# Norm and turn of a segment's x moved into the selection ahead, decay products and mixing loads moved, gathers held to three under way

## The edit

Six things are altered. (1) x of the next segment is loaded at `h_done` of the block ahead, into another part of the work buffer; its squares, its root and its scaling stand at the points "top" of that block, ScalarE does the scaling and all copies of the turned x, and TensorE turns it at "top" 1. The first two weights are loaded there too. (2) The decay products stand at the second chunk of the projection, in another PSUM bank. (3) The loads of the delta net's inputs are issued behind chunk 28 of the projection, before its last stores; the waits for the stores stand in `mixing`. (4) The gate is loaded apart, with a semaphore of its own. (5) Gather n of each ring waits until gather n-3 of the same ring has landed. (6) The weights of the points and the points allowed to take a turn of the PEER weights differ at the projection's end and start.

```diff
+UNDER_WAY = 3
...
-                yield ("p", segment_before(b), n), 5.0 if n < NCH else 1.5, None if token_turn_pending(n) else 1
+                yield ("p", segment_before(b), n), 5.0 if n < NCH else 2.5, None if n < 4 or token_turn_pending(n) else 1
...
-        x_seg = work[:, A0:A0 + SEG * D].rearrange("p (n d) -> p n d", n=SEG)
-        x_scratch = work[:, A0 + SEG * D:A0 + (SEG + 1) * D]
+        x_seg = work[:, 2048:2048 + SEG * D].rearrange("p (n d) -> p n d", n=SEG)
+        x_scratch = work[:, 0:D]
...
             def x_loads(g):
                 if g:
-                    sp.wait_ge(idx_ready, SEG * g)
+                    sp.wait_ge(h_done, SEG * g)
...
             def w_load(g, j):
...
+                elif j == ahead - 1:
+                    sp.wait_ge(x_turned, SEG * (g + 1))
+                elif g:
+                    sp.wait_ge(best_shifted, SEG * g)
...
-                sp.wait_ge(ab_done, g + 1)
-                for p in range(SEG):
-                    sp.dma_start(d_ab[b0 + p], ab_out[:, 8 * p:8 * p + 8]).then_inc(ab_stored, 16)
+                    if n == 5:
+                        sp.wait_ge(ab_done, g + 1)
+                        ...
+                    if n == Z0 + 4:
+                        sp.wait_ge(projected, NCH * (g + 1))
+                        for q in range(4):
+                            sp.wait_ge(o_stored[q], 16 * (stores_before(NCH, q) * g + stores_before(Z0, q)))
+                        for q in range(2):
+                            sp.wait_ge(tok_stored[q], 16 * (TOKS // 2) * (g + 1))
+                        sp.wait_ge(ab_stored, 16 * SEG * (g + 1))
+                        gdn_loads(b0)
...
             def gather_u(n):
...
+                if n >= UNDER_WAY:
+                    m = n - UNDER_WAY
+                    pool.wait_ge(u_landed[m % RU], 16 * (m // RU + 1))
...
             def gather_v(n):
...
+                if n >= UNDER_WAY:
+                    v_wait(pool, n - UNDER_WAY)
...
@@ ScalarE, in mixing @@
-                for q in range(4):
-                    at("top", q)
+                g = segment_before(b + 1) if b + 1 < NB else None
+                if g is not None:
+                    x_squares(g)
+                at("top", 0)
+                if g is not None:
+                    x_seeds(g)
+                at("top", 1)
+                if g is not None:
+                    x_scale(g)
+                at("top", 2)
+                if g is not None:
+                    x_copies(g)
+                at("top", 3)
...
@@ VectorE @@
-                v.tensor_scalar(x_seg[:, n, :], x_seg[:, n, :], r8[:, n:n + 1], -0.5, ALU.mult, ALU.mult).then_inc(x_scaled, 1)
+                v.tensor_scalar(r8, r8, -0.5, None, ALU.mult).then_inc(x_meaned, 1)
...
+                    if n == 2:
+                        ab_first(g)
+                    if n == 4:
+                        ab_second(g)
...
-                dve.wait_ge(gdn_landed, 96 * (b + 1))
+                dve.wait_ge(gdn_landed, 80 * (b + 1))
...
+                    if g_next is not None:
+                        (x_mean, x_root)[q](g_next)
                     at("top", 1 + q)
...
@@ TensorE, in mixing @@
                     at("top", q)
+                    if q == 1 and g is not None:
+                        pe.wait_ge(sc_copied, 4 * b + 4)
+                        x_turns(g)
+                    if q == 2 and g is not None:
+                        pe.wait_ge(xT_act, SEG * (g + 1))
```

More of the change, by code:

```diff
@@ L66, in norm_count @@
     return number("gs", n)
+Z0 = min(n for n in range(NCH) if CH[n][0] == "z")
 def needs_tokens(n):
@@ L261, in hybrid_layer_kernel @@
         xT = work[:, 0:KC * ST].rearrange("p (k t) -> p k t", k=KC)
-        w_slots = [work[:, 2048 * (1 + n):2048 * (2 + n)].rearrange("p (k c) -> p k c", k=KC) for n in range(PW)]
+        w_work = [work[:, 2048 * n:2048 * (n + 1)].rearrange("p (k c) -> p k c", k=KC) for n in (2, 1)]
         v_flat = v_ring[:, :, :].rearrange("p s d -> p (s d)")
-        w_first = w_slots + [v_flat[:, 2048 * n:2048 * (n + 1)].rearrange("p (k c) -> p k c", k=KC) for n in range(PW_FIRST - PW)]
+        w_v = [v_flat[:, 2048 * n:2048 * (n + 1)].rearrange("p (k c) -> p k c", k=KC) for n in range(PW_FIRST - PW)]
+        w_slots = [w_work[0], *w_v, w_work[1]]
         A0 = 6144
@@ L283, in hybrid_layer_kernel @@
         tr_bank = bank(ox, 1)[:, 0:ST]
-        ab_bank = bank(zz, 0)[:, 0:16]
+        ab_bank = bank(ox, 1)[:, 0:16]
         AB = A0 + 21 * ST + 2 * 264
@@ L287, in hybrid_layer_kernel @@
         ab_y = work[:, AB + 32:AB + 40]
+        ab3 = ab_bank.rearrange("p (b c) -> p b c", b=SEG)
+        ab_y3, ab_e3 = ab_y.rearrange("p (b c) -> p b c", b=SEG), ab_e[:, 8:16].rearrange("p (b c) -> p b c", b=SEG)
+        ab_o3 = ab_out.rearrange("p (b c) -> p b c", b=SEG)
         u_flat = u_ring[:, :, :].rearrange("p s d -> p (s d)")
@@ L353, in hybrid_layer_kernel @@
         x_squared, x_meaned, x_seeded, x_scaled = sem("x_squared"), sem("x_meaned"), sem("x_seeded"), sem("x_scaled")
-        x_turned, xT_act, xT_dve = sem("x_turned"), sem("xT_act"), sem("xT_dve")
+        x_turned, xT_act, gates_done = sem("x_turned"), sem("xT_act"), sem("gates_done")
         w_landed = [sem(f"w_landed{n}") for n in range(PW_FIRST)]
@@ L368, in hybrid_layer_kernel @@
         wq_landed, wout_early, wout_late = sem("wq_landed"), sem("wout_early"), sem("wout_late")
-        gdn_landed = sem("gdn_landed")
+        gdn_landed, gate_landed = sem("gdn_landed"), sem("gate_landed")
         g_split, g_summed, ex_ready, ex_done = sem("g_split"), sem("g_summed"), sem("ex_ready"), sem("ex_done")
@@ L426, in v_row, with v_wait @@
             return v_ring[:, slot, :] if slot < RV else u_ring[:, slot - RV, :]
+        def v_wait(engine, m):
+            slot = v_slot(m)
+            if slot < RV:
+                engine.wait_ge(v_landed[slot], 16 * v_filled(m))
+            else:
+                engine.wait_ge(u_landed[slot - RV], 16 * (u_filled(slot - RV) + v_filled(m)))
         block = ctx.enter_context(nc.Block())
@@ L433, in slot_of @@
                 return j % PW_FIRST, j // PW_FIRST
-            first = len(range(j % PW, NP, PW_FIRST))
-            return j % PW, first + (NP // PW) * (g - 1) + j // PW
+            slot = (0, PW_FIRST - 1)[j % PW]
+            first = len(range(slot, NP, PW_FIRST))
+            return slot, first + (NP // PW) * (g - 1) + j // PW
         def w_slot(g, j):
-            return (w_first if g == 0 else w_slots)[slot_of(g, j)[0]]
+            return w_slots[slot_of(g, j)[0]]
         @block.sync
@@ L494, in projection @@
                                          o_ring[m % 4]).then_inc(o_stored[m % 4], 16)
-                sp.wait_ge(ab_done, g + 1)
-                for p in range(SEG):
-                    sp.dma_start(d_ab[b0 + p], ab_out[:, 8 * p:8 * p + 8]).then_inc(ab_stored, 16)
+                    if n == 5:
+                        sp.wait_ge(ab_done, g + 1)
+                        for p in range(SEG):
+                            sp.dma_start(d_ab[b0 + p], ab_out[:, 8 * p:8 * p + 8]).then_inc(ab_stored, 16)
+                    if n == Z0 + 4:
[6 more added lines that the diff above has]
+                        gdn_loads(b0)
             def projection_stored(g):
@@ L501, in projection_stored @@
                     sp.wait_ge(o_stored[n], 16 * stores_before(NCH, n) * (g + 1))
-                for n in range(2):
-                    sp.wait_ge(tok_stored[n], 16 * (TOKS // 2) * (g + 1))
-                sp.wait_ge(ab_stored, 16 * SEG * (g + 1))
             def key_loads(b, j):
@@ L517, in key_loads, with gdn_loads @@
                 sp.dma_start(v_t[j % 2], d_v[b - j]).then_inc(vj_landed[j % 2], 16)
-            def mix_loads(b):
+            def gdn_loads(b):
                 if b:
@@ L525, in mix_loads, with attention_loads @@
                     sp.dma_start(dst, s2).then_inc(gdn_landed, 16)
-                sp.dma_start(gate, d_gate[b]).then_inc(gdn_landed, 16)
+            def attention_loads(b):
+                sp.dma_start(gate, d_gate[b]).then_inc(gate_landed, 16)
                 if b:
@@ L546, in _ @@
                 sp.dma_start(dst, src).then_inc(rows_landed, 16)
-            for j in range(PW_FIRST):
-                w_load(0, j)
+            w_load(0, 0)
+            sp.dma_start(w_ab[:, :, :], w_in[0].rearrange("(k p) n -> p k n", p=P)[:, :, COL_AB:COL_AB + 2 * GH]).then_inc(ab_landed, 16)
             for dst, src in pair_loads:
                 sp.dma_start(dst, src).then_inc(pairs_landed, 16)
-            sp.dma_start(w_ab[:, :, :], w_in[0].rearrange("(k p) n -> p k n", p=P)[:, :, COL_AB:COL_AB + 2 * GH]).then_inc(ab_landed, 16)
+            for j in range(1, PW_FIRST - 1):
+                w_load(0, j)
             for n, keys in enumerate((peer_sub_keys_1, peer_sub_keys_2)):
                 sp.dma_start(heads(sub_in[n], PH), keys[0].rearrange("h k d -> k h d")).then_inc(sub_landed, 16)
```

(129 more changed lines are left out.)

## The computation

```python
def hybrid_layer(x, norm1_w, w_in, ...):
    h = rms_norm(x, norm1_w)
    proj = jnp.einsum('bsd,dc->bsc', h, w_in)
    sb_qkv, gdn_qkv, gdn_gate, gdn_a, gdn_b = jnp.split(proj, ...)
    ...
    log_decay = -jnp.exp(gdn_a_log) * jax.nn.softplus(gdn_a + gdn_dt_bias)
    write = jax.nn.sigmoid(gdn_b)
    ...
    x = x + jnp.einsum('bsc,cd->bsd', mix, w_out)
    x = x + peer_ffn(rms_norm(x, norm2_w), ...)

def peer_ffn(hn, ...):
    ...                                   # top 16 of 256 candidates per head -> experts, gates
        u = u_table[eb]                   # 128 rows of 4 KB per token
        act = jax.nn.gelu(jnp.einsum('thkd,td->thk', u, xb)) * gb
        vv = v_table[eb]
        return jnp.einsum('thk,thkd->td', act, vv)
```

## The kernel as it stood

| what | value |
|---|---|
| median of three executions | 3618.7 us |
| the profiled execution, its time and its span | 3625.08 us, 3623.2 us |
| TensorE matmul busy | 2349.3 us (65%) |
| VectorE busy | 2326.9 us (64%) |
| GpSimd busy | 2297.4 us (63%) |
| ScalarE busy | 836.4 us (23%) |
| moved by DMA | 1276.22 MB, of it 1073.87 MB by the gathers' queue |
| fastest slices of the page | 409 GB/s |

### One profiled run, no edit

How to read it: one execution, slowest core, us unless ns; L and a number is a source line. 1 busy time by engine, 2 the same in 40 slices (tenths; PEclk the granted TensorE clock), 3 DMA queues, 4 the chain that set the end, 5 groups by cost and what they waited for, 6 DMA issues and landing times.

```text
span 3623.2 us, 46325 instructions
## 1 busy us (share of the span) xinstructions
PE 2349.3 (65%) x16193; PEld 1422.1 (39%) x16193; DVE 2326.9 (64%) x5433; ACT 836.4 (23%) x2304; POOL 2297.4 (63%) x2091
## 2 busy tenths in 40 slices
PE   7663654748838748767838757758755876344477
PEld 6543444535515526544515435535432443000011
DVE  4337888857697587666697686757685768544400
ACT  3330102323113113313113213323311421111122
POOL 1002564657777777667777776657737767777775
PEclk9886777878858859968858868868876877555555
DMA  7532776999999999999999999999969999999999
GB/s 258 196 146 105 282 266 250 364 368 365 409 362 381 409 373 375 407 349 379 409 369 388 409 373 374 410 348 380 409 262 362 389 409 382 373 409 409 409 403 369
DMA packets 398903, 1276.22 MB, mean 352 GB/s; under 512 B 44301, under 2 KB 99666, under 8 KB 389458
## 3 DMA queue, kind: packets, MB, share of 16 engines
q0 software_dynamic: 294912, 1073.87, 76.6%
q1 hardware_dynamic: 85330, 157.45, 12.0%
q10 hardware_dynamic: 18432, 41.95, 3.2%
HBM read 1232.18 MB, written 40.93 MB: 351 GB/s over the span
## 4 chain that ended last, share of the span: by engine, by line
POOL 25%; PE 21%; DVE 20%; DMA 18%; issue 9%; ACT 3%; DVEq 3%; ACTq 1%; SPq 0%; POOLq 0%
POOL v_ring L655 12%; PE zz L1408 12%; POOL u_ring L640 12%; DMA v_ring<-in_peer_v,idxT 11%; DVE u_ring L998 7%; PE rr L1408 3%; PE va L1408 3%; DMA u_ring<-in_peer_u,idx 3%; PE ox L1408 1%; DVE work L1322 1%; DVE work L1324 1%; DMA work<-d_gate 1%; POOL u_ring L655 1%; DVE work L1034 1%; PE rr L1412 1%
## 5 line engine op out<-in xcount | busy, mean ns | idle before, releaser
L640 POOL DMA_INDIRECT u_ring<-in_peer_u,idx x1024 | 1177.9, 1150 | 839.1 <-DVE work L1338 384.5
L998 DVE SCALAR_TENSOR_TENSOR u_ring<-u_ring,hn_t 128x1024 f32<-128x1024 f32 x1024 | 1222.2, 1221 | 390.7 <-DMA u_ring<-in_peer_u,idx 387.5
L655 POOL DMA_INDIRECT v_ring<-in_peer_v,idxT x960 | 1049.4, 1093 | 442.9 <-issue 250.2
L1408 PE MATMUL va<-v_ring,column 128*32 128x256 f32 x7680 | 753.7, 498 | 626.4 <-DMA v_ring<-in_peer_v,idxT 590.8
L1408 PE MATMUL zz<-work 128*128 128x256 f32 (+3 forms) x3264 | 736.4, 386 | 48.3 <-DVE work L1175 12.4
L1408 PEld LDWEIGHTS zz<-work 128*128 128x128 f32 (+1 forms) x3264 | 554.2, 209 | 254.2 <-issue 135.3
L1408 PEld LDWEIGHTS va<-v_ring,column 128*32 128x32 f32 x7680 | 199.5, 125 | 1113.4 <-DMA v_ring<-in_peer_v,idxT 923.5
L721 ACT ACTIVATE column<-onehot,wT 128x32 f32<-128x32 f32 x1024 | 284.0, 314 | 838.1 <-PE va L1408 790.1
L1412 PE MATMUL zz<-ident,work 128*128 128x128 f32 x40 | 11.3, 426 | 218.0 <-DVE work L1338 183.3
L1408 PE MATMUL zz<-work,w_q_t 128*128 128x128 f32 x1024 | 132.8, 294 | 1.7 <-DVE work L1240 1.7
L1408 PEld LDWEIGHTS zz<-work,w_q_t 128*128 128x128 f32 x1024 | 128.0, 208 | 14.4 <-issue 12.3
(11 more groups left out here) (246 smaller groups left out, 2517.7 us busy)
## 6 DMA issues: line engine op xcount, KB each, us to landing
work<-d_w SPq DMA_DIRECT2D x42, 1024.0 KB, 9.2
work<-in_w_out ACTq DMA_DIRECT2D x64, 512.0 KB, 9.5
u_ring<-in_peer_u,idx POOLq DMA_INDIRECT x1024
v_ring<-in_peer_v,idxT POOLq DMA_INDIRECT x960
work<-d_kT SPq DMA_DIRECT2D x36, 256.0 KB, 8.0
work<-d_v SPq DMA_DIRECT2D x36, 256.0 KB, 6.2
work<-in_x SPq DMA_DIRECT2D x16, 512.0 KB, 6.8
work<-in_w_in SPq DMA_DIRECT2D x8, 1024.0 KB, 6.1
```

What stands on the lines that cost most here:

```text
L640: g.indirect_dma_start(u_ring[:, n % RU, :], None, u_rows, bass.IndirectOffsetOnAxis(idx[b % 2][:, s:s + 1], 0)).then_inc(u_landed[n % RU] ...
L655: g.indirect_dma_start(v_row(n), None, v_rows, bass.IndirectOffsetOnAxis(idxT[b % 3][:, t:t + 1], 0)).then_inc(v_landed[slot] if slot < RV ...
L998: v.scalar_tensor_tensor(u_ring[:, m % RU, :], u_ring[:, m % RU, :], 1.0, hn_t[b % 2][:, :], ALU.mult, ALU.mult, accum_out=dots[:, s:s + 1 ...
L1408: return t_.matmul(out_, lhsT, rhs, start=start, stop=stop, skip_group_check=True)
```

## Measured

Slower: a run takes 2.5% more time than it did.

The changed kernel is slower: 3711.68 us median against 3619.31 us (eight executions each), ratio 1.0253 with a 95% interval of 1.0234 to 1.0272. The profiled execution has a span of 3708.1 us (3623.2 before).

The account below looks back on a forecast made before the run. The prediction took the DMA engines, held almost full by gathers from about 800 us, as the limit. Gains of 48 us at inner boundaries and 10 us behind the first segment, less 23 us, gave 3584 us, range 3530 to 3645 us.

Parts of the forecast that it names:

- The cost in the last stretch: Behind the last dot product, with only v gathers left: 1.6 us per gather instead of 1.43, 23 us lost.
- six under way cover the landing while both rings are fed: While u and v gathers both run: six transfers of 1.28 us cover the shortest landing of 4.0 us.
- the way to the other side: While both rings are fed: the limit starves the DMA engines by 3%, 90 us, giving 3674 us; chance of slower 0.18.
- The gain at the inner boundaries: At six places, the starts and ends at three inner segment boundaries: 7 us per start, 9 us per end, about 48 us.
- nearly all of this off the chain: At each of three inner boundaries: about 18 us of waits at the end and 18.4 us at the start, some 33 us removed.
- The 10 us behind the first segment: Behind the first segment, where nothing is gathered yet: a gain of 10 us, kept whole.
- The work moved into the selection: Rival posed after the measurement: moved work costs blocks ahead some 10 us each, the limit only behind the last indices; no chance given.

## Review

### Why the prediction was wrong

The main cause of the slowdown is the limit of three gathers under way for each ring. With the limit lifted and all else of the change kept, the kernel took 3581.12 us, 1.4% less than before (ratio 0.9858); with the limit alone added to the kernel before, it took 3750.57 us, 3.2% more (ratio 1.0322). The whole change is 2.5% slower: the limit costs some 120 to 140 us and the rest of the change gives 44 to 50. Of the 128 us between the forecast of 3584 us and the measured 3711.68, the last stretch makes 52, the limit ahead of it 56 and the smaller gain 14.

**The cost in the last stretch was mis-sized, for its landing time was not a gather's.** The prediction saw the mechanism (in the last stretch, with v gathers alone, three transfers do not cover the way from an issue to the next) but put it at 1.6 us a gather in place of 1.43, 23 us in all. Measured were 1.96 us a gather and 75 us. It reckoned with 4.0 us, the shortest time to landing in the tile view of `v_ring`, and 1.2 us from there to the next issue's end. These make 5.2 us for three and 1.73 us each, more than its 1.6. And the 4.0 us is the time of another kind of transfer. The list of DMA issues of the kernel before gives median times to landing for the 12 transfers of 1 MB that SyncE sent through this buffer in the first 120 us, and none for the gathers (and the tile view of `v_ring` from 300 us on, where the gathers run, has no line on landing at all):

```profile
v_ring<-in_peer_v,idxT POOLq DMA_INDIRECT x960
...
v_ring<-in_w_in SPq DMA_DIRECT2D x6, 1024.0 KB, 6.1
d_w<-v_ring SPq DMA_DIRECT2D x6, 1024.0 KB, 5.3
...
u_ring<-in_peer_v,idxT POOLq DMA_INDIRECT x64
```

So the trace before could not tell how long a gather takes with two others under way; that the median in the earlier trace rows, 5.5 us, is close to it is chance. The changed kernel shows it: of seven gathers timed in its last stretch none landed in under 4.9 us, the median was 5.3, and with 0.2 us from the landing to the next issue's start that is 5.5 us for three, 1.83 us each away from the ends. (The issue's own 0.94 us, which the prediction's 1.2 us contains, is already inside the landing time, counted from the issue's start.) By the Trainium skill, "DMA: Bandwidth & Descriptors", section "Anatomy of one DMA — SWDGE (gpsimd) path", a transfer issued by GpSimd takes about 2.0 us and its bytes over 436 GB/s; for 0.52 MB that is an estimate of 3.2 us. By that figure three under way would keep up with 1.28 us a gather and the limit would cost nothing. The traces do not agree: none of those seven landed in under 4.9 us.

**That six under way cover the landing while both rings are fed was wrong.** The prediction put this term at nothing: it set 7.7 us, six transfers of 1.28 us, against the same 4.0 us. From the second block's indices to the last block's (670 to 3077 us in the changed kernel), gathers of u rows landed like this, for the one in nine that the trace can time, and in the second row like this from there to the last dot product:

```profile
DMA to landing us min/median/max: 4.0/7.6/13.9
...
DMA to landing us min/median/max: 6.0/6.6/7.7
```

About half of the first took longer than 7.7 us. Between the first and the last indices GpSimd waited some 300 us in all for landings (196.6 us for u rows and 108.6 us for v rows from 400 us on), where without the limit it waited for none; most of that replaced other waits, and the stretch took 40 us more, on either kernel. From the last indices to the last dot product the rate was 386 GB/s in place of 399 to 402 and the time 16 to 19 us longer. That this too is the limit's cost is shown, since it goes with the limit; the way it comes about there is open, for the landings timed there were under 7.7 us and GpSimd waited for only 6.6 us of them (its issuing instructions were busy for 281 us in place of 270 to 271). GpSimd issues the gathers of both rings in one order, so a wait for one ring's landing also holds the other's next gather (this is read from the code; no run separated the two rings). The prediction named a limit that starves both rings as the way to the other side and priced it at 90 us; measured are 56 us, with the last stretch adding 52 us more than its term. It gave the outcome a chance of 0.18, on a landing time that no gather had shown.

**The gain at the inner boundaries was about right.** Forecast: 48 us. Without the limit, the three stretches from a segment's indices to its mixing took 203.6, 229.7 and 225.3 us, against 219.6, 248.1 and 251.6 before, 61 us less; the blocks between them took 11 us more, net 50 us. The way there was also as argued: about 33 us of waits left the chain at each boundary in the forecast, but only 16 to 26 us came back as time, since the gathers fill the DMA engines. The working behind the 48 us came out in part only. It took the rate of a window at each of six places and set it to 409 GB/s; with the limit lifted, the windows at the same distance from the third segment's start and the last segment's end show 347 GB/s where it had been 312, and 407 where it had been 256:

```profile
1332.00:1362.00 30.00, 26.21 (x163) 19.83 (x164) 20.19 (x45) 7.25 (x26) 23.65 (x21) 0.81 0.95 347
...
2382.00:2407.00 25.00, 15.68 (x128) 9.29 (x120) 20.41 (x40) 4.54 (x14) 19.81 (x18) 0.82 1.03 407
```

Reckoned in the prediction's way, all six such places together gave back 29 us, so that the sum came out so near is in part luck. What was too hopeful is that the change takes "nearly all of this off the chain": at a segment's end VectorE still idles 6.3 to 8.3 us for the mixing inputs, where it had idled 16.2 to 17.9, since the loads are issued only when the stores of all chunks ahead of the gate's have landed.

**The 10 us behind the first segment did not come.** Its mixing began at 171.7 us before and at 177.3 us in the changed kernel with the limit lifted (168.5 us in the kernel before with the limit added, 174 to 175 us in the other changed kernels, so the loss is 2 to 9 us). From the last product of its projection to its mixing it took 16 us in place of 21, but the projection ahead became 10 us longer. Its first seven chunks were multiplied by 41.5 us before and by 51.6 us now: 0.6 us later start, 4.3 us for the decay product that now stands there, and 5.2 us for a slower TensorE. The prediction asked what left the end of this stage and not what it put at the front, in a stretch where TensorE sets the pace (busy for all of every window from 20 to 42 us).

**The work moved into the selection was not the cause.** It was the rival explanation for the time between the boundaries: from the first to the last indices, what is left beside the three stretches with a projection took 58 us longer in the changed kernel. With the limit lifted and the moved work kept, it took 11 us longer, and these may be the moved work. The rest came from the limit, which costs the same 40 us up to the last indices on the kernel that has no moved work at all.

### What to carry to other kernels

A limit on transfers under way is a latency bound: the time per transfer is the landing time plus the way to the next issue, divided by the number allowed, and it has to stay under the transfer time at full rate (here 5.5 us over three, against 1.28). Before taking a landing time from a view, see which transfers it counts: a buffer's row can hold others that pass through it and leave out the ones you ask about. If no row shows the landing, run the limit alone first, for it is a change of a few lines. Check each stretch by itself; the one with a single stream paid most here, 75 us of 131. When a change bundles reordering with such a limit, price the limit in every stretch in which the DMA engines are full, for there it took back time directly, while shortening the main chain gave back 16 to 26 us of 33 at each boundary.

### What the runs showed of the hardware

A gather of 0.52 MB with only two others under way landed in 4.9 to 6.7 us (median 5.3, seven timed) in the changed kernel, and in 4.5 to 6.5 us (median 5.3, seven timed) in the kernel before with the limit added, although three of them use just 281 GB/s of the 405 that the same gathers reach without the limit. One more under way raised the rate from 277 to 330 GB/s over the stretch, and the median landing to 5.9 us. With three under way in each of two rings the rate was 386 GB/s in place of 399 to 402.

With the decay product (32 products of 8 columns, 4.3 us) behind the second chunk, TensorE's granted clock fell from its full level of 2.4 GHz to the half level of 1.2 GHz for some 6 us. Windows of the changed kernel with the limit lifted, from 24 to 36 us (columns: stretch, length, busy time of TensorE, its weight loads, VectorE, ScalarE and GpSimd, granted clock as a share of full, DMA share, GB/s), and below them two of the same windows of before:

```profile
24.00:28.00 4.00, 4.00 (x28) 3.69 (x27) 2.52 (x8) 1.25 (x4) 0.00 (x0) 1.00 0.42 153
28.00:32.00 4.00, 4.00 (x22) 3.82 (x22) 1.96 (x7) 0.27 (x1) 0.00 (x0) 0.62 0.89 228
32.00:36.00 4.00, 4.00 (x11) 3.17 (x11) 0.00 (x0) 0.00 (x0) 0.00 (x0) 0.52 0.71 291
```

```profile
24.00:28.00 4.00, 4.00 (x20) 3.52 (x19) 2.21 (x6) 1.98 (x6) 0.00 (x0) 1.00 0.36 118
...
32.00:36.00 4.00, 4.00 (x20) 3.54 (x19) 1.56 (x5) 0.69 (x2) 0.00 (x0) 1.00 0.63 260
```

TensorE is busy for all 4 us of each, but with the clock at a half it finished 11 products, and 20 before. It happened at the same place in all four kernels that have the decay product behind the second chunk, and in neither of the two that have it at the end. In the changed kernels the first products after 16.7 us were slow as well (8 in the 4 us from 16 us in the changed kernel, against 18 before; weight loads of up to 337 ns against 190), behind an idle stretch of 2.7 us that was 1.2 us before, and there the clock record shows the full level. The longer idle stretch is not needed for this slow start: the kernel before with the limit added, with its 1.2 us of idle, finished 11 products in the same 4 us. There the clock did not fall later. Whether the narrow products alone lowered it in the other kernels was not separated.
